# The q weights of a hybrid encoder layer in two transfers of 1 MB instead of four of 512 KB

### What does this kernel compute?

```python
h = rms_norm(x, norm_mix[l])                       # x: 512 tokens x 1024
proj = jnp.einsum("bsd,de->bse", h, w_in[l])
b_c, c_c, x_c, q, k, v, mq, g = jnp.split(proj, cuts, axis=-1)   # q: 512 columns
...
q = rms_norm(q.reshape(bsz, s, N_HEADS, HD), q_norm[l])
a = sliding_window_attention(q, k, v, rel_bias, sinks[l])
...
mk, mv = jnp.split(jnp.einsum("bmd,de->bme", rms_norm(mem, norm_mem[l]), w_mem_kv[l]), 2, axis=-1)
...
x = x + jnp.einsum("bsd,de->bse", merged, w_o[l])
up = causal_dwconv(jnp.einsum("bsd,df->bsf", h2, w_up[l]), ffn_conv_w[l], ffn_conv_b[l])
x = x + jnp.einsum("bsf,fd->bsd", jax.nn.silu(gt) * val, w_down[l])
```

### What was edited?

One constant goes from 4 to 2. With it each q piece holds four blocks of 128 input rows instead of two, so that the two halves of the q matmuls use one piece each instead of two; the sizes of the transfers, the slots and the waits follow from it.

```diff
-Q_PIECES = 4
+Q_PIECES = 2
 STAGE_SLOTS, SPLIT_SLOTS = 10, 6
```

### What does the profiler show before the change?

The page is one execution under the profiler, slowest core; times in us unless marked ns, Lnnn a source line. Parts: engine busy times, 40 slices in busy tenths (PEclk is TensorE's granted clock), DMA queues, the critical chain, the costliest instruction groups (busy, mean ns, idle before and its releaser), DMA issues.

```text
span 246.8 us, 2995 instructions; the slowest of 8 cores (245.3 to 246.8 us)
## 1 busy us (share of the span) xinstructions
PE 231.5 (94%) x1080; PEld 144.9 (59%) x1080; DVE 206.1 (84%) x208; ACT 180.9 (73%) x254; POOL 38.2 (15%) x44
## 2 busy tenths in 40 slices
PE   0499999999999999999999999999999999999893
PEld 0336687776666467656666664466666656578640
DVE  0314969995799999998889998798999999999934
ACT  2214792948997979998678676869999999999400
POOL 0001211002012000000000000400033444438500
PEclk9999999999999999999999999999999999999999
DMA  6999999999999999899999999999999999999701
GB/s 164 226 374 329 332 332 324 354 339 333 348 347 339 347 329 325 270 341 295 324 320 345 356 348 336 323 405 328 328 339 351 344 333 324 348 347 291 262 0 43
DMA packets 12296, 76.76 MB, mean 311 GB/s; under 512 B 1422, under 2 KB 1784, under 8 KB 3834
## 3 DMA queue, kind: packets, MB, share of 16 engines
q1 hardware_dynamic: 11760, 75.44, 90.9%
q10 hardware_dynamic: 522, 1.14, 1.9%
HBM read 76.04 MB, written 0.27 MB: 309 GB/s over the span
## 4 chain that ended last, share of the span: by engine, by line
PE 57%; DVE 31%; issue 4%; DMA 4%; ACT 3%; SPq 0%; ACTq 0%
DVE stage_lo L997 22%; PE bank L476 13%; PE bank L478 13%; PE bank L477 13%; PE bank L489 6%; DMA stage<-w_q_dram 4%; PE bank L513 3%; PE bank L560 3%; DVE up_t L1284 2%; DVE taps L1272 2%; PE bank L701 2%; DVE taps L1278 1%; ACT w_hi L731 1%; PE bank L627 1%; PE bank L585 1%
## 5 line engine op out<-in xcount | busy, mean ns | idle before, releaser
L997 DVE TENSOR_TENSOR stage_lo<-stage,w_hi 128x2048 fp32r<-128x2048 f32 (+1 forms) x65 | 146.0, 2259 | 8.9 <-ACT w_hi L731 8.6
L731 ACT ACTIVATE w_hi<-stage 128x2048 fp32r<-128x2048 f32 (+1 forms) x65 | 120.7, 1880 | 9.1 <-DMA stage<-w_mq_dram 4.4
L476 PE MATMUL bank<-w_hi,h_hi 128*66 128x512 f32 (+1 forms) x192 | 77.2, 402 | 0.0
L477 PE MATMUL bank<-stage_lo,h_hi 128*66 128x512 f32 (+1 forms) x192 | 75.6, 394 | 0.0
L478 PE MATMUL bank<-w_hi,h_lo 128*66 128x512 f32 (+1 forms) x192 | 75.6, 394 | 0.0
L478 PEld LDWEIGHTS bank<-w_hi,h_lo 128*66 128x66 f32 (+1 forms) x192 | 26.2, 137 | 18.2
L476 PEld LDWEIGHTS bank<-w_hi,h_hi 128*66 128x66 f32 (+1 forms) x192 | 26.4, 138 | 16.0 <-issue 0.7
L477 PEld LDWEIGHTS bank<-stage_lo,h_hi 128*66 128x66 f32 (+1 forms) x192 | 26.3, 137 | 15.6 <-issue 0.3
L934 POOL TENSOR_TENSOR stat<-stat,neg_half 128x2 f32<-128x2 f32 (+3 forms) x7 | 9.2, 1318 | 140.4 <-DVE stat L1030 140.4
L960 POOL TENSOR_TENSOR act<-up_t 128x128 f32<-128x128 f32 x11 | 14.6, 1330 | 46.6 <-ACT up_t L903 46.6
L749 ACT ACTIVATE tok<-bank,stat 66x512 f32<-66x512 f32 x14 | 9.6, 687 | 13.3 <-PE bank L489 7.3
(11 more groups left out here) (128 smaller groups left out, 226.0 us busy)
## 6 DMA issues: line engine op xcount, KB each, us to landing
stage<-w_up_dram SPq DMA_DIRECT2D x22, 1024.0 KB, 10.4
stage<-w_gate_dram SPq DMA_DIRECT2D x12, 1024.0 KB, 13.3
stage<-w_down_dram SPq DMA_DIRECT2D x8, 1024.0 KB, 13.1
stage<-w_conv_dram SPq DMA_DIRECT2D x6, 1024.0 KB, 28.8
stage<-w_branch_dram SPq DMA_DIRECT2D x6, 1024.0 KB, 7.6
stage<-w_o_dram SPq DMA_DIRECT2D x4, 1024.0 KB, 8.9
stage<-w_q_dram SPq DMA_DIRECT2D x4, 512.0 KB, 11.5
stage<-w_mk_dram SPq DMA_DIRECT2D x2, 1024.0 KB, 19.9
```

The costliest lines, as they stand in the source:

```text
L476: nc.tensor.matmul(dst, x_hi, hi, start=first, stop=False)
L477: nc.tensor.matmul(dst, x_hi, lo, start=False, stop=False)
L731: nc.scalar.activation(w_hi[:, s % SPLIT_SLOTS, 0:WIDTH[PIECES[n]]], staged(n), ACT.Copy).then_inc(hi_ready, 1)
L997: nc.vector.tensor_tensor(stage_lo[:, n % STAGE_SLOTS, part], staged(n), w_hi[:, s % SPLIT_SLOTS, part].bitcast(f32), ALU.subtract).then_i ...
```

### How fast was the old version?

| what | before |
|---|---|
| median of 3 runs | 249.66 us (249.25 to 250.31) |
| the profiled execution's own time | 248.69 us |
| its span on the slowest core | 246.8 us (cores: 245.3 to 246.8) |
| TensorE busy | 231.5 us, 94% |
| VectorE busy | 206.1 us, 84% |
| ScalarE busy | 180.9 us, 73% |
| moved by DMA | 76.76 MB, mean 311 GB/s |

### Faster or slower?

The edit cost 0.51% of the run time.

The kernel with two transfers takes 251.07 us, the one before 249.28 us (medians of 18 runs each). The ratio is 1.0051, with a 95% interval of 1.0033 to 1.0068: 1.3 us slower.

A forecast was written before the change was run, and what follows sets the result against it. TensorE, waiting for the first q weights and then busy without a gap to 42 us, was taken as the bound. Landing 1.2 us later, less 0.6 us back, left about 0.6: 249.66 + 0.6 = 250.2 us, range 249.0 to 251.5 us.

The forecast's parts named there:

- The later landing: Ahead of the first q matmul: the first q piece, now 1 MB, lands about 1.2 us later.
- much of the next 512 KB had already moved: First q transfer: its landing at 11.26 us came late for its bytes, so 1 MB lands only about 1.2 us later.
- The 0.6 us that was to come back: Inside the first eight q matmuls: weight loads no longer wait 0.6 us for a q piece, returning 0.6 us.
- Nothing hides it: After q: k and v matmuls, q transposes and memory keys follow directly, so about 0.6 us reaches the end.
- The other side: q weight transfers: 8192-byte rows move faster, the first 1 MB lands no later than the half; 248.8 us, no own chance.
- within 0.5%: Whole kernel: time changes by no more than 0.5% either way, chance 0.63; slower by over 0.5% had 0.24.

### Why was the prediction right in direction and half the size?

**The main cause.** The first q matmul now waits for 1 MB instead of 512 KB, at a time when TensorE is still running at half pace (q matmuls 0.85 us apart instead of 0.43). On the mean of the cores it starts at 11.43 us instead of 9.78 us, and 1.4 us of that reach the end. Three transfers with the 1 MB first cost as much (ratio 1.0068, 1.0044 to 1.0093); with the 1 MB last no cost can be seen (1.0008, 0.9987 to 1.0029). With the transfers of before left as they are and only the wait made one for both 512 KB, the kernel took 1.0101 of the time before. That the late start costs through the pace, and not by itself, is shown less directly. With matmuls of no use put ahead of q, long enough to hold its start at 12.62 us but keeping TensorE at full pace, the kernel with two transfers took 0.9971 of the time before. With shorter ones, which end before the weights land, some cores kept full pace and some fell back to half. Two cores of one execution started q at the same 10.92 us: the one at full pace ended at 244.5 us, the one that fell back at 246.5 us.

**The later landing.** Forecast: the first piece lands about 1.2 us later, somewhat under the 1.5 us that 512 KB take at 356 GB/s. Measured: the first q matmul starts 1.65 us later on the mean of the cores. The mechanism held; the term was 0.4 us too small. The argument that much of the next 512 KB had already moved when the first landed was made from the slowest core. There the first q transfer landed at 11.26 us, while the first q matmul of the other cores started between 8.1 and 11.1 us.

**The 0.6 us that was to come back.** This is the step that failed. The prediction read "weight load waits 0.6 us for a q transfer" as a wait that fewer pieces would remove. The timeline of that core shows the same 0.62 us idle time before the weight loads ahead of it, put down to issue: it was the half pace of TensorE, and not a wait for the piece that the label names. TensorE did wait there on two other cores, 0.7 and 0.3 us, which is 0.1 us of the mean. That went, but no gain was left: the stretch from the first q matmul to the bias vector, the work right behind the eight, went from 5.53 to 5.79 us on the mean, as more of the eight matmuls ran at 0.85 us instead of 0.43 us apart. Without this term the prediction's own numbers give 249.66 + 1.2 = 250.9 us (with it 250.26 us, put down as 250.2), and the measured ratio on the same base is 249.66 x 1.0051 = 250.9 us. That the two agree is in part luck: the landing was 0.4 us later than forecast, the pace added 0.3 us, and 0.5 us came back where nothing was expected to.

**"Nothing hides it."** Nearly right. On the slowest core there was nothing to absorb the delay. On four of the eight cores TensorE waited 0.2 to 1.0 us for the k and v weights before the change and no longer does; together with the waits for the memory tokens that gave back 0.5 us of the mean. The same slack is a likely reason why cores at full pace lost nothing: with short useless matmuls ahead of q, the seven at full pace with four transfers waited 0.65 to 1.5 us for the k and v weights, the four with two transfers 0.4 us or not at all.

**The other side** (larger rows move faster, 248.8 us) did not come true. It needed the 1 MB to land as early as the 512 KB did. The Trainium skill, page "DMA: Bandwidth & Descriptors", section "Bandwidth", advises batching transfers to 1 MB and more for rate. In the first 12 us the slowest core moved 207 GB/s after and 190 GB/s before, which are two different cores, so the trace neither shows nor rules out some gain in rate. What counted here for the first q transfer was when it had landed.

**The range** of 249.0 to 251.5 us held the 251.07 us. The likeliest class was "within 0.5%", with 0.63. The ratio came out at 1.0051, on its edge, and its interval lies on both sides of it.

### What carries over to other kernels?

The first transfer that an engine waits for should be small, and a later one that it does not wait for can be larger: here no cost of 512 KB, 512 KB, 1 MB could be seen, and 1 MB, 512 KB, 512 KB cost the whole 1.3 us and more. Before an idle time is called a wait that a change would remove, compare it with the gaps beside it; if they are all equal, as the 0.62 us ahead of each weight load here, it is the pace of the engine. In a kernel of eight cores, read the start-up on all of them, since the slowest core of one execution tells neither the mean nor the next execution's slowest.

### What did the runs show of the hardware?

- At the start of the kernel TensorE runs q matmuls 0.85 us apart and then 0.43 us apart, a factor of two, although the granted clock reads 1.00 in both. Only a fall after full pace shows in that figure: 0.79 over 8 us on a core of the kernel with two transfers and short useless matmuls ahead of q, where weight loads went from 0.14 to 0.24 us. Those are the two levels of 2.4 and 1.2 GHz. The Trainium skill, page "TensorE: Matmul & The Clock Gate", section "What's actually happening", says that the throttled state is the default and that activity releases it. By that the half pace at the start is the ordinary one, and the traces agree: with useless matmuls right up to the first q matmul, all eight q matmuls ran at full pace on all sixteen cores of two profiled executions.
- TensorE can lose full pace again around a wait for a transfer. With the short useless matmuls, which end before the weights land, and two transfers, the cores that fell back had idled 2.4 to 3.4 us ahead of q; of those that kept their pace three had idled 1.8 us or less, and one 2.6 us. So the length of the wait alone does not decide it.
- Two transfers of 512 KB with 256 KB between them, waited for together, landed later than one of 1 MB with the 256 KB behind it: the first q matmul at 12.67 us against 11.43 us, one execution of each.
- Once the memory keys had begun, the rest of the kernel took the same time in all nine kernels, 215.9 to 216.0 us on the mean of the cores, whatever had happened before them.
